# Reordering the four in-order queues of a chunked RWKV-7 scan

**Profile.** One profiled execution on the slowest core, in us unless ns is written; L12 is line 12 of the kernel. 1 busy time (PEld: TensorE's weight loads), 2 busy tenths in 40 slices (PEclk: granted clock), 3 DMA queues, 4 the chain that ended last, 5 costly groups with the idle time before them and its releaser, 6 DMA issues. The chain is left out here.

```text
span 2570.4 us, 56958 instructions
## 1 busy us (share of the span) xinstructions
PE 2311.9 (90%) x24172; PEld 1455.2 (57%) x24172; DVE 1137.1 (44%) x2231; ACT 798.5 (31%) x2003; POOL 622.8 (24%) x913
## 2 busy tenths in 40 slices
PE   5799999989969998999999598989898998988598
PEld 2355555544534443554444477777777777777354
DVE  3111111111354667002131466666666666666684
ACT  2100111102323553221000244444444444444221
POOL 0000000001221332000000444444445454544242
PEclk8899999999979998999999799999999999999699
DMA  6500000033011665555431334333333333231532
GB/s 257 212 25 16 16 16 16 16 149 129 27 41 30 176 192 157 161 154 175 163 114 58 104 92 149 92 85 94 84 94 83 92 83 93 83 95 50 186 122 87
DMA packets 296657, 261.79 MB, mean 102 GB/s; under 512 B 105440, under 2 KB 255200, under 8 KB 293856
## 3 DMA queue, kind: packets, MB, share of 16 engines
q1 hardware_dynamic: 296416, 258.32, 32.2%
HBM read 178.54 MB, written 79.69 MB: 100 GB/s over the span
## 5 line engine op out<-in xcount | busy, mean ns | idle before, releaser
L770 PE MATMUL ps<-xt,w_slab 128*128 128x512 f32 (+1 forms) x1376 | 552.7, 558 | 30.3 <-DMA w_slab<-in_w 19.5
L770 PEld LDWEIGHTS ps<-xt,w_slab 128*128 128x128 f32 x1376 | 260.1, 192 | 317.8 <-issue 259.7
L341 PE MATMUL ps<-h,fw_slab 128*128 128x512 f32 (+1 forms) x768 | 279.1, 525 | 11.4 <-DMA time_tab_ctx<-in_tctx 11.4
L1675 PE MATMUL ps<-M,AT 64*64 64x64 f32 x6400 | 270.0, 224 | 5.3 <-DVE M L1575 2.5
L1438 POOL TENSOR_TENSOR SP<-Q,decay 64x128 f32<-64x128 f32 x304 | 138.6, 456 | 462.5 <-DVE Q L1615 433.3
L1675 PEld LDWEIGHTS ps<-M,AT 64*64 64x64 f32 x6400 | 219.3, 135 | 48.7 <-issue 14.6
L1675 PE MATMUL ps<-TT,MT 64*64 64x64 f32 x5120 | 216.4, 223 | 17.8 <-ACT XT L1500 15.1
L341 PEld LDWEIGHTS ps<-h,fw_slab 128*128 128x128 f32 x768 | 146.9, 191 | 142.4 <-issue 135.8
L1675 PEld LDWEIGHTS ps<-TT,MT 64*64 64x64 f32 x5120 | 177.6, 135 | 48.8 <-issue 37.9
L1561 DVE COPY_PREDICATED TT<-mask,ps 128x256 f32<-128x256 int32 x400 | 166.8, 435 | 75.4 <-PE ps L1675 72.7
L532 POOL TENSOR_TENSOR xt<-scaled_out,xt 128x1024 f32<-128x1024 f32 x10 | 23.5, 2346 | 699.9 <-DVE scaled_out L565 699.9
(11 more groups left out here) (194 smaller groups left out, 3115.0 us busy)
## 6 DMA issues: line engine op xcount, KB each, us to landing
feat<-feature_scratch SPq DMA_DIRECT2D x160, 256.0 KB, 2.8
feature_scratch<-k_feats SPq DMA_DIRECT2D x64, 320.0 KB, 5.2
w_slab<-in_rwin SPq DMA_DIRECT2D x32, 512.0 KB, 5.9
feature_scratch<-k_feats SPq DMA_DIRECT2D x24, 640.0 KB, 6.7
mod_slab<-in_modw SPq DMA_DIRECT2D x8, 1536.0 KB, 6.6
Q<-v_token_scratch SPq DMA_DIRECT2D x320, 32.0 KB, 2.5
Z<-v_token_scratch SPq DMA_DIRECT2D x320, 32.0 KB, 2.2
fgo<-in_modw SPq DMA_DIRECT2D x8, 1024.0 KB, 10.7
```

The costliest lines, as they stand in the source:

```text
L341: mm = pe.matmul(ps[:, b0 + b, 0:n], wi[:, half, k, :], h0[:, k, a:a + n], start=k == 0, stop=k == KT - 1)
L770: mm = pe.matmul(ps[:, bank, 0:n], w[:, i % 2, k, :], src[:, k, a:a + n], start=k == 0, stop=k == KT - 1)
L1675: mm = pe.matmul(out[o, b, :], L[o, b, :], R[o, b, :], start=True, stop=True)
```

**Timings so far.**

- time, median of 3: 2570.68 us (2570.28 to 2571.34)
- the profiled execution's own time, its span: 2572.18 us, 2570.4 us
- PE, PEld busy (share of the span): 2311.9 us (90%), 1455.2 us (57%)
- DVE, ACT, POOL busy: 1137.1 us (44%), 798.5 us (31%), 622.8 us (24%)
- PE busy in 1900 to 2000 us, granted clock: 89.95 us of 100, 1.00
- DVE, ACT, POOL busy in the same stretch: 65.19, 48.97, 45.13 us of 100

**Task.**

```python
def step(s, inp):
    r_t, w_t, k_t, v_t, a_t, b_t = inp
    sa = jnp.einsum('bhij,bhj->bhi', s, a_t)
    s = s * w_t[:, :, None, :] + sa[..., None] * b_t[:, :, None, :] + v_t[..., None] * k_t[:, :, None, :]
    return s, jnp.einsum('bhij,bhj->bhi', s, r_t)
state, y = lax.scan(step, state, tuple(tm(t) for t in (r, w, k, v, a, b)), reverse=reverse)
```

**Change tried.** Only the order of instructions in the queues, and two waits, change. On TensorE the first products of chunk c+2 come ahead of m of 4, t of 8 comes behind the second products, the state product comes ahead of the products of y, and m of 8 comes behind y. On ScalarE the copy R comes first, the exponentials come behind the copies of SA and AT, and the copy of y comes ahead of that of m of 8. On VectorE the state sum comes ahead of the masking of the ar rows (`first_ak`). The wait for the SA copy stands in `state` for every chunk, and no longer in `y_state`.

```diff
@@ ScalarE, period
+                if Q_:
+                    r(j, c, 0)
                 if B_:
                     second(j, c + 1, "m4")
-                if Q_:
-                    r(j, c, 0)
-                if ahead or c + 3 < NCH:
-                    exps(j, c + 3)
                 if Q_:
                     sa(j, c, 0)
                 if A_:
                     first_at(j, c + 2)
+                if ahead or c + 3 < NCH:
+                    exps(j, c + 3)
+                if Q_ and is_lat(c):
+                    y(j, c, 0)
                 if B_:
                     second(j, c + 1, "m8")
                 if A_:
                     first_bk(j, c + 2)
-                if Q_ and is_lat(c):
-                    y(j, c, 0)
                 if Q_:
                     r(j, c, 1)
                     sa(j, c, 1)
@@ VectorE, period
                     second_t(j, c + 1, 8)
+                if Q_:
+                    state(j, c, 0)
                 if A_:
                     first_ak(j, c + 2)
-                if Q_:
-                    state(j, c, 0)
                 if B_:
                     second_mt(j, c + 1, 8)
@@ TensorE, state and y_state
                 l = lng(c)
-                if not is_lat(c):
-                    pe.wait_ge(asa, count("four", j, c, 2 * sub + 2))
+                pe.wait_ge(asa, count("four", j, c, 2 * sub + 2))
...
             def y_state(j, c, sub):
                 l = lng(c)
-                pe.wait_ge(asa, count("four", j, c, 2 * sub + 2))
@@ TensorE, period
                     r(j, c, 0)
-                if B_:
-                    m4(j, b)
                 if A_:
                     products(j, a, 0)
                 if B_:
-                    t(j, b, 8)
+                    m4(j, b)
                 if Q_:
                     sa(j, c, 0)
                 if A_:
                     products(j, a, 1)
                 if B_:
-                    m(j, b, 8)
-                if lat:
-                    y_state(j, c, 0)
+                    t(j, b, 8)
                 if Q_:
                     state(j, c, 0)
                 if lat:
+                    y_state(j, c, 0)
                     y(j, c, 0)
+                if B_:
+                    m(j, b, 8)
                 if Q_:
                     r(j, c, 1)
...
                     m(j, b, 16)
-                if lat:
-                    y_state(j, c, 1)
                 if Q_:
                     state(j, c, 1)
                 if lat:
+                    y_state(j, c, 1)
                     y(j, c, 1)
```

More of the change, by code:

```diff
@@ L1639, in period @@
                     state(j, c, 1)
+                if A_ and is_lat(c + 2):
+                    first_r(j, c + 2)
                 if A_:
-                    if is_lat(c + 2):
-                        first_r(j, c + 2)
                     first_mt2(j, c + 2)
```

**Effect.** Change in run time: +0.62%.

| | before | after |
|---|---|---|
| time, median of 4 runs each | 2571.01 us | 2587.80 us (2583.64 to 2588.68) |
| ratio to before | | 1.0062, 95% interval 1.0045 to 1.008 |
| profiled span | 2570.4 us | 2586.6 us |
| PE busy (24172 matmuls in both) | 2311.9 us | 2353.5 us |
| a latent period, r to r | 11.79 us | 12.17 us |

A forecast was written before the change was run, and what follows sets the result against it. The scan, 80 periods of four in-order queues, was taken as bound by a nearly always busy TensorE. About 0.25 us a period, 0.1 where BKt sets the second SA, taken as 0.18 x 80 = 14 us, gave 2556 us, range 2535 to 2574.

The forecast's parts named there:

- behind it the order to the period's end keeps its length: Latent period, behind t of 2 (forecast near 6.9 us instead of 7.16): the rest up to the next r takes unchanged time.
- only TensorE's waits could be gained: Latent period, r to r, 11.79 us: TensorE is nearly all busy, so a gain can come only from its waits.
- The waits that were to go: Latent period: second r's wait on the state sum (0.6 us) and m of 4's on the XT copy (0.19) vanish.
- The waits that were to be handed on: Latent period: t of 16 waits about 0.4 us, second SA 0.3 to 0.5; t of 2 starts near 6.9.
- The way to a slower kernel that was named: Masking and BKt half a microsecond later than placed: second SA starts 0.2 us later, about 2587 us; chance of slower 0.16.

**Why the prediction was wrong.**

In what follows t and m with a number are the doubling levels, r, SA, state, y_state and y the products of the sequential part, and "the swap" is the state product put ahead of y_state.

**The main cause.** The change put the state product (128 rows by 64 columns) ahead of y_state (64 by 64), and so made TensorE change the shape of its products two times more in each sub-chunk of a latent chunk. Each swap cost 0.29 us. With that one swap undone and the rest of the change kept, the kernel took 2551.8 us instead of 2587.8, against 2568.9 and 2571.0 of the kernel before on the two occasions. The swap alone, in sub-chunk 1 of the kernel before, cost 13.9 us, though every product in it was the same and the state product even came earlier.

What the runs isolate is the order. That the changes of shape are what costs in it is a reading, since in the new order y also follows y_state directly and adds to the same sums, and no run separates the two. The context chunks of the kernel before speak for the shapes: there the state product stands alone between two levels, with nothing added to it, and it starts 0.57 us behind the level and 0.38 us ahead of the next. The kernel after has the same 0.57 from m of 16 to state and 0.38 from y to m of 2; the latent chunks of the kernel before, with state and y in a row, had 0.33 from y to m of 2.

**The step that failed: "behind it the order to the period's end keeps its length".** That, and the premise that only TensorE's waits could be gained, took the products as costing the same in any order. From m of 16 to m of 2 they took 1.71 us where they had taken 1.43, without a wait. The same swap in sub-chunk 0 made t of 8 to m of 8 1.75 us instead of 1.46, so that m of 8 started 4.7 us into the period where 4.3 was forecast. The sum left out two times 0.29 us in a latent period.

**The waits that were to go went.** The wait on XT and the second r's wait on the state sum are no longer in the trace: the second r starts 5.29 us into the period instead of 5.88, where 4.8 was forecast, and the swap made up 0.28 us of what was missing (5.01 us with the swap undone).

**The waits that were to be handed on came, and without the swap at the forecast size.** With the swap undone t of 16 started 5.56 us, t of 2 6.96 us and m of 16 7.47 us into the period; forecast for t of 2 was 6.9. The latent period fell by 0.22 us (forecast 0.18 to 0.25), and the kernel by 17.1 us (forecast 14). The context chunks show the same inside the full change: they have no y_state, hence no swap, and all but one of their periods fell from 11.56 to 11.33 us.

**In the full change a second cost came on top, on VectorE.** The later m of 8 put VectorE's transpose behind a wait of 0.32 us on ScalarE's copy, and the masking of A behind it then ran beside GpSimd's bk products and took 0.64 us instead of 0.41. So t of 2 waited 0.42 us on the transpose of A and started 7.37 us into the period (6.9 forecast, 7.16 before), and t of 16 to t of 2 took 1.53 us for 0.91 before. Moving that masking and transpose ahead of the transpose of m of 8 brought the full change to 2551.5 us, so this wait was as much on the path as the swap. The two are coupled. Undoing both gave 2559.9 us, slower than undoing either: the second SA then waits 0.36 us on the copy of R, as it does with the swap alone undone, and m of 16 starts 0.64 us behind t of 2 instead of 0.51, right behind VectorE's later masking of t of 16.

**The sum as it was.** In a latent period r to t of 16 lost 0.42 us, t of 16 to t of 2 gained 0.62, m of 16 to m of 2 gained 0.28, and 0.11 came back at the end, where m of 2 to the next r shrank from 2.69 to 2.58 us: 0.38 us in all, by rounding. A whole pair of heads (from the first context r to the next such r) took 119.02 us for 116.37. Eight times 2.65 would be 21 us; the span grew by 16.2. From the first pair's first r to the last pair's it was 834.4 us for 817.1, as the second pair grew by 1.05 us only (one context period in it took 13.75 us before and 12.18 after); the scan began 0.5 us earlier, and from the last pair's first r to the end of the span it was 0.6 us less.

**The way to a slower kernel that was named** (the second SA starting 0.2 us later, 2587 us) gave the right time for the wrong reason: the second SA started 6.50 us into the period, earlier than the 6.77 before.

**What a page says of it.** The Trainium skill, page "TensorEngine Tiling (Array Packing)", section "Key Properties", says that changing the tiling mode, as distinct from the tile, drains TensorE. The trace agrees as far as it goes: the start-to-start times grew by 0.29 us where two mode changes were added, with no wait before them. That it is a drain, and not another cost of the change, no run here shows. What m of 8, moved between y and the second r, costs by itself was not tried.

**What to carry to other kernels.**

When TensorE is the busy engine and its products are small, read its queue as a sequence of shapes: write down rows by columns of each group and count the changes before moving one for the sake of a wait. Price a reordering from start-to-start times of neighbours in both orders, since the ends of matmuls are modelled. A rise of PE's busy time at an unchanged count of matmuls is a hint to look there and no more: it rose by 41.6 us in the full change, but also by 33.5 us with the masking of A moved ahead on VectorE and by 15.0 us with that and the swap undone, and both of these kernels were faster than the one before. After a wait is removed, ask for each queue what it now runs beside: here one edit on either of two engines turned 16.8 us of loss into 17 us of gain, and both together into 9 us of gain.

**What the runs showed of the hardware.**

Moving the 128 by 64 state product ahead of the 64 by 64 y_state, which adds a pair of changes of shape, cost 0.29 us with float32 groups whose starts otherwise stand 0.28 to 0.51 us apart. From m of 16 to m of 2 every kernel with the swap took 1.71 to 1.75 us, and every one without it 1.41 to 1.46. A 128-row group alone between two levels stood 0.57 us behind the one and 0.38 ahead of the other already in the context chunks of the kernel before (m of 16, state, m of 2):

```profile
1943.02 0.64 PE L1675 MATMUL ps<-TT,MT 64*64 64x64 f32 x16
1943.59 0.45 PE L1745 MATMUL ps<-Z,BKt 128*64 128x64 f32 x8
1943.97 0.68 PE L1675 MATMUL ps<-TT,MT 64*64 64x64 f32 x16
```

VectorE's masked copy of A with all operands in SBUF (mask and AT read, MT written) took different times beside GpSimd. These are its groups in the kernel after and in the one with the swap undone, 1500 to 2300 us:

```profile
L1561 DVE COPY_PREDICATED MT<-mask,AT 128x256 f32<-128x256 int32 x67 | 41.3, 616 | 0.0
```

```profile
L1561 DVE COPY_PREDICATED MT<-mask,AT 128x256 f32<-128x256 int32 x70 | 27.8, 397 | 0.0
```

The mean is 616 ns in the first, where in a latent period GpSimd's bk product had started 0.40 us earlier (1960.73 and 1961.13), and 397 ns in the second, where the copy started first by 0.01 us (1966.19 and 1966.20). The Trainium skill, page "SBUF — State Buffer", section "SBUF: two separate sides", says that VectorE instructions with two SBUF inputs and GpSimd instructions that read SBUF share a pair of ports, held by whoever starts first for the whole instruction. The trace agrees with this: the copy lost 0.2 us where it came second. In the kernel after that bk product ended at 1961.47 and the copy at 1961.77; with the masking of A moved ahead on VectorE the copy came 0.16 us behind GpSimd's scaling of the state, took 0.65 us and ended 0.30 us behind it too (1963.01 and 1963.31). No run here took the GpSimd work away to show it alone.
